# Delta rule: query turns early into two banks, bank pairs swapped from round 3, decays and blends moved within round 3

## The chip, the core and the metric

One core of one Trainium2 chip (trn2). The metric is the device time of one execution in microseconds. The kernel before takes 2794.0 us (median of 3 runs, 2793.98 to 2794.89).

## What is computed

The program is a two-part transformer block over 256 tokens (with 256 context tokens) in float32. The part that matters here is the bidirectional delta rule (RWKV-7) of the first block: 8 heads of 64 channels, two directions, a context scan followed by a latent scan.

```python
def rwkv_scan(s0, r, decay, k, v, kk, a, reverse, emit):
    def step(s, inp):
        w_t, k_t, v_t, kk_t, a_t = inp[:5]
        s_kk = jnp.einsum('bhvk,bhk->bhv', s, kk_t)
        s = (s * w_t[:, :, None, :]
             - s_kk[..., None] * (kk_t * a_t)[:, :, None, :]
             + v_t[..., None] * k_t[:, :, None, :])
        y = jnp.einsum('bhvk,bhk->bhv', s, inp[5]) if emit else None
        return s, y
```

Here `decay = exp(-exp(-softplus(-wl) - 0.5))`, `a = sigmoid(a0 + ...)` is the rate, and the key of each direction is `k * (1 + (a - 1) * k_a)`. The blend `a * k_a + (1 - k_a)` is the factor in that key.

## The kernel before

The function `delta` runs this scan in chunked form: the 512 tokens of each direction are cut in four steps of 128 tokens (two chunks of 64), both directions in one step. Steps 0 and 1 are the context, steps 2 and 3 the latents, which also give outputs. A step has 32 units (2 directions, 8 heads, 2 chunks), held as 16 units on two halves of the partitions, in 8 batches (`NG` = 8). For each unit a 64 x 64 triangular system is inverted by repeated squaring.

Every engine has its own program, and the order of work is written out by hand with semaphores. One step goes like this.

1. TensorE makes the pair matrices of the step (lines 826 to 832), VectorE masks them (1174, 1180, 1186). TensorE projects the next step's decay inputs (`project`), and ScalarE takes their sigmoid (1051).
2. **Rounds 0 to 5** (`square_round`, line 895) do the squaring. A round has four quarters (k = 0 to 3), each writing two PSUM banks, b = 2k and 2k + 1; `rbank` says which. In rounds 1 to 3 a quarter is 48 matmul records in the profile (a float32 matmul of the source shows as two), in round 4 it is 32, in round 5 it is 16. ScalarE copies the powers out of each bank (1085, in round 5 1100), VectorE adds the identity to the sums (1197, 1200, in round 5 a copy, 1195). ScalarE takes the banks in the order 0, 1, 2, ...; VectorE in the order 1, 0, 3, 2, .... On an even bank VectorE waits for ScalarE's copy, on an odd bank ScalarE waits for VectorE's sum.
3. Behind round 0: TensorE computes the next step's rates (`rates`) and the w products (846), ScalarE the rates' sigmoids (`gains`, 1060), VectorE the tails (`tails`, 1165 and 1166) and the copies of the w products (1222).
4. Behind round 1: `turn_tokens` transposes six tiles (861), rates b, keys k and queries q of each direction, into banks 4 to 7. ScalarE copies b and k (1096), VectorE the queries (`query_out`, 1210 and 1211, eight copies in all).
5. Behind round 2: TensorE computes the next step's cumulative log decays (`logs`, 794) into banks 4 and 5; ScalarE loads the Exp table and takes four Exp of them (`decays`, 1070); VectorE computes the eight blends (`blend`, 1129) into `tmp`. GpSimd (POOL) waits for the blends of a direction, multiplies them by the key (1034), and multiplies the rates by `kk` (1036).
6. After round 5: the solution (925), the chunk factors, the state's advance, and on VectorE the `operands` of the next step, which need the decays and POOL's products.

`emptied` is what TensorE waits for before a quarter writes its banks. In round 3, for banks 4 to 7, that is all of:

```python
pe.wait_ge(S["tok"], 4)
pe.wait_ge(S["tok_q"], 2)
pe.wait_ge(S["w_out"], 2)
if not last:
    pe.wait_ge(stages[step + 1]["decays"], 4)
```

(`tok`: ScalarE's copies of b and k; `tok_q`: VectorE's copies of the queries; `w_out`: the copies of the w products.) Every engine takes its instructions in order, so a waiting instruction holds all that stand behind it. The last step has no next step, and so no `rates`, `logs`, `decays`, `blend` or products.

Of the kernel before, what the change touches and what calls it, by code (L numbers as in the profile page):

```python
# [18 lines left out]
ALU = mybir.AluOpType  # L19
# [16 lines left out]
PAIRS = NH // 2  # L36
# [668 lines left out]
def delta(C, Z, W, B):  # L705
# [11 lines left out]
    bank = C.bank  # L717
# [4 lines left out]
    def tok(n, d):  # L722
        return slice(P * tile(n, d), P * tile(n, d) + P)
# [26 lines left out]

    xbank = lambda d, q, j: bank[(2, 3, 0, 1)[2 * q + j]]
    mbank = lambda d, j: bank[6 - 2 * d + j]
    rbank = lambda s, b: bank[b % 4 if s < 3 else b]
    batch = lambda b: slice(2 * groups[b - b % 2][1] + groups[b][0] * NH + b % 2,
                            2 * groups[b - b % 2][1] + groups[b][0] * NH + b % 2 + 3, 2)

# [2 lines left out]
        return c ^ (i & (s - 1) & 1) if s else c  # L759

    tbank = lambda t: bank[4 + t % 4]
    turns = [(d, what) for d in range(2) for what in ("b", "k", "q")]
    now = lambda n, i: (2 * n + i) % 3
    chunk = lambda i, d: i if d == 0 else 1 - i

    with nc.Block() as block:
        @block.tensor
        def _(pe):
# [18 lines left out]
            def logs(n):  # L787
                S = stages[n]
                for d, side in enumerate(SIDES):
                    pe.wait_ge(S["sig"], d + 1)  # L790
                    pe.wait_ge(stages[n - 1]["tok"], 4)
                    pe.wait_ge(stages[n - 1]["tok_q"], 2)
                    for p in range(PAIRS):
                        ins = pe.matmul(bank[4 + d][:, p * P:(p + 1) * P], W["sig"][:, d, p * P:(p + 1) * P],
                                        C.sq[side + "_in"], start=True, stop=True)
                    ins.then_inc(S["logs"], 1)

            for step in range(STEPS):
                S = stages[step]
# [64 lines left out]
                def taken(s, b):  # L864

                    if s < SQ:
                        pe.wait_ge(S["power"], s * NG + b + 1)
                    pe.wait_ge(S["summed"], s * NG + b + 1)

                def emptied(s, b):  # L870

                    if s < 3 and b >= 4:
                        taken(s, b - 4)
                    elif s in (1, 2) or s == 3 and b < 4:
                        taken(s - 1, b + 4)
                    elif s == 3:
                        pe.wait_ge(S["tok"], 4)
                        pe.wait_ge(S["tok_q"], 2)
                        pe.wait_ge(S["w_out"], 2)
                        if not last:  # L880
                            pe.wait_ge(stages[step + 1]["decays"], 4)

# [128 lines left out]
        @block.gpsimd  # L1011
        def _(pool):
            def whole(d):
                return ein[:, d, :, CH - 1 if d == 0 else 0:P:CH]

            pool.memset(SH[:, 0, :, :, :], 0.0).then_inc(stages[0]["zero"], 1)
            for step in range(STEPS):
                S = stages[step]
                if step:
                    pool.wait_ge(stages[step - 1]["state"], 4)  # L1020
                    pool.wait_ge(S["decays"], 4)
                else:
                    pool.wait_ge(S["first"], 4)
                for d in range(2):
                    for c in range(CC):
                        pool.tensor_tensor(FT[:, c, d, :, :], C.masks[:, 4, :].unsqueeze(1).broadcast_to([P, PAIRS, CH]),
                                           whole(d)[:, :, c:c + 1].broadcast_to([P, PAIRS, CH]), ALU.mult)\
                            .then_inc(S["whole"], 1)
                if step + 1 < STEPS:
                    after = stages[step + 1]  # L1030
                    pool.wait_ge(S["tails"], 4)
                    for d in range(2):
                        pool.wait_ge(after["rate"], PAIRS * (d + 1))
                        pool.tensor_tensor(B["kn"][:, d, :, :], tmp[:, d, :, :], Z["k"][:, :, tok(step + 1, d)], ALU.mult)\
                            .then_inc(after["keys"], 1)
                        pool.tensor_tensor(B["bb"][:, d, :, :], W["a"][:, d, :, :], W["kk"][:, :, tok(step + 1, d)], ALU.mult)\
                            .then_inc(after["keys"], 1)
                if step < 2:
                    continue
                pool.wait_ge(S["operands"], 2)  # L1040
                if step > 2:
                    pool.wait_ge(stages[step - 1]["y_state"], 2)
                pool.tensor_copy(ZT[:, :, :, :], qr[:, :, :, P:2 * P]).then_inc(S["queries"], 1)

        @block.scalar
        def _(act):
# [17 lines left out]
            def decays(n):  # L1064
                S = stages[n]
                for d in range(2):
                    act.wait_ge(S["logs"], d + 1)
                    act.wait_ge(stages[n - 1]["whole"], 4)
                    for dst, scale in ((ein, 1.0), (eneg, -1.0)):
                        act.activation(dst[:, d, :, :].rearrange("p a c -> p (a c)"), bank[4 + d][:, :], ACT.Exp,  # L1070
                                       scale=scale).then_inc(S["decays"], 1)

            for step in range(STEPS):
# [5 lines left out]
                for s in range(SQ):  # L1079
                    to, of = (slice(0, 2), slice(0, 2)) if s < SQ - 1 else (slice(3, 4), slice(2, 3))  # L1080
                    for b in range(NG):
                        act.wait_ge(S["round"], s * (NG // 2) + b // 2 + 1)
                        if b % 2:
# [1 line left out]
                        act.activation(MP[:, batch(b), to, :], rbank(s, b)[:, 0:384]  # L1085
                                       .rearrange("p (u a t) -> p u a t", u=2, a=3)[:, :, of, :], ACT.Copy)\
                           .then_inc(S["power"], 1)
                    if s == 2 and not last:
                        decays(step + 1)
                    if s == 0 and not last:  # L1090
                        gains(step + 1)
                    if s == 1:
# [27 lines left out]

        @block.vector
        def _(dve):
            def blend(n, d):
                S = stages[n]
                a = W["a"][:, d, :, :]
                dve.wait_ge(S["a"], d + 1)
                dve.wait_ge(stages[n - 1]["turned"], 3 * d + 1)
                for p in range(PAIRS):
                    dve.tensor_scalar(tmp[:, d, p, :], a[:, p, :], C.v["k_a"][:, p:p + 1],
                                      C.v["one_minus_k_a"][:, p:p + 1], ALU.mult, ALU.add).then_inc(S["rate"], 1)  # L1130

            def operands(n, d):
                S = stages[n]
                parts = lambda a: a.rearrange("p a (c t) -> p a c t", c=CC)
# [8 lines left out]
                if n >= 2:  # L1143
                    if n > 2:
                        dve.wait_ge(stages[n - 1]["queries"], 1)
                    dve.tensor_tensor(qr[:, d, :, P:2 * P], Z["r"][:, :, lat(n, d)], ein[:, d, :, :], ALU.mult)\
                       .then_inc(S["made"], 1)
                dve.wait_ge(S["keys"], 2 * d + 2)
                dve.tensor_tensor(kn[n][:, d, :, :], kn[n][:, d, :, :], eneg[:, d, :, :], ALU.mult)\
                   .then_inc(S["made"], 1)  # L1150
                dve.wait_ge(S["made"], (4 if n >= 2 else 3) * (d + 1))
                S.link(dve, dve.tensor_tensor(bb[n][:, d, :, :], bb[n][:, d, :, :], eneg[:, d, :, :], ALU.mult), "operands")

            first_operands(stages[0], dve, F, W["kk"], 1)
            for step in range(STEPS):
# [69 lines left out]
                for s in range(1, SQ):  # L1225
                    for b in range(NG):
                        advance_sums(s, b ^ 1)
                    if s == 1:
                        for d in range(2):
                            query_out(d)  # L1230
                    if s == 2 and not last:
                        for d in range(2):
                            blend(step + 1, d)
                for b in range(0, NG, 2):
                    advance_sums(SQ, b)
                if not last:
# [2957 lines left out]
```

## Time and profile before

| | us |
|---|---|
| median of 3 runs | 2794.0 |
| profiled execution | 2793.91 |
| its span | 2791.9 |
| the delta rule, from about 255 to 480 in the span | 225 |
| PE, DVE, ACT, POOL busy in the whole span | 2489.1, 1981.9, 1148.4, 689.9 |

Times are microseconds, unless marked ns. PE is TensorE's matmul side and PEld its weight loads; DVE is VectorE, ACT ScalarE, POOL GpSimd. A timeline row gives the start in the span, the length from the first start to the last end, the engine, the line of the kernel, the operation, the tiles written and read, the shape, and xN for N instructions in a row. In brackets stands how long the engine was idle ahead of the row and what ended that; "issue" means that it waited for nothing that the profile shows. Tile names can be those of another use of the same memory: `b_mp` is `MP`, `z_q` is `tmp`, `z_kb` holds `kn` and `bb`, `ring` holds `X`, `RQ` and more. Some matmul records can be missing.

### The profile page before, as it was taken

What the parts mean: (1) busy time and instruction counts of PE and PEld (TensorE: products, weight loads), DVE (VectorE), ACT (ScalarE), POOL (GpSimd) and SP (SyncE); (2) the same over time, 40 slices, a digit from 0 to 9 for tenths busy, and PEclk for the clock granted to TensorE, in tenths of its full rate; (3) what the DMA queues carried; (4) which work ended last, traced back from release to release, by engine and by line L of the source; (5) the groups of instructions that cost most, each with busy time, mean ns of one, the idle gap of its engine ahead of it and who ended that gap; (6) DMA issues with size and microseconds to landing.
All of it is one profiled execution on the core that took longest, in us unless ns stands there. A gap on an engine that the chain in (4) does not pass through costs nothing. (4 is left out here: it accounts for less than half of the span.)

```text
span 2791.9 us, 45377 instructions
## 1 busy us (share of the span) xinstructions
PE 2489.1 (89%) x18054; PEld 1761.3 (63%) x18054; DVE 1981.9 (71%) x4152; ACT 1148.4 (41%) x2255; POOL 689.9 (25%) x608
## 2 busy tenths in 40 slices
PE   7998877899999999999987778789999999777787
PEld 6997776788888899875543333359998555333333
DVE  5567876689999566677777777655667776777765
ACT  4246654378887545432221222235543222222222
POOL 0011110000015000034454444410002445444442
PEclk9999999999999999999999998999999999999989
DMA  8651001389998443679999999984367999999997
GB/s 322 253 212 32 5 4 53 124 320 369 376 372 320 173 164 136 269 306 421 421 417 421 421 421 421 421 325 150 138 241 274 421 421 420 421 421 422 421 422 297
DMA packets 123238, 835.49 MB, mean 299 GB/s; under 512 B 15562, under 2 KB 20844, under 8 KB 22676
## 3 DMA queue, kind: packets, MB, share of 16 engines
q0 software_dynamic: 77696, 563.91, 49.0%
q1 hardware_dynamic: 45332, 268.69, 25.2%
q8 instruction: 143, 2.34, 0.3%
q14 instruction: 67, 0.55, 0.1%
HBM read 831.23 MB, written 1.05 MB: 298 GB/s over the span
## 5 line engine op out<-in xcount | busy, mean ns | idle before, releaser
L3501 PE MATMUL bank<-uv_rows,z_o 128*128 128x512 f32 x872 | 426.3, 634 | 90.8 <-ACT z_o L3576 90.8
L3501 PEld LDWEIGHTS bank<-uv_rows,z_o 128*128 128x128 f32 x872 | 170.8, 201 | 317.8 <-issue 198.0
L3927 DVE CUSTOM_DVE_ANT_0 uv_rows<-uv_rows,ring 128x1024 f32<-128x1024 f32 x218 | 265.3, 1223 | 145.5 <-DMA uv_rows<-in_peer_uv,peer_index 145.3
L3361 POOL DMA_INDIRECT uv_rows<-in_peer_uv,peer_index x218 | 244.6, 1122 | 405.7 <-PE bank L3501 270.7
L3501 PE MATMUL bank<-query_weights,z_o 128*128 128x512 f32 x544 | 266.3, 638 | 51.7 <-ACT z_o L3576 51.7
L3568 ACT ACTIVATE peer_gelu<-peer_act 128x4 f32<-128x4 f32 (+1 forms) x138 | 28.3, 205 | 679.3 <-DVE peer_act L3927 679.3
L2048 DVE TENSOR_TENSOR moe_halves<-ring,moe_halves 128x1024 fp32r<-128x1024 f32 x240 | 285.6, 1221 | 28.2 <-ACT moe_halves L1966 25.9
L3501 PE MATMUL bank<-z_mg,z_o 128*128 128x512 f32 x528 | 247.3, 613 | 45.0 <-ACT z_o L3576 45.0
L3576 ACT ACTIVATE z_o<-square,peer_wts 128x128 f32<-128x128 f32 x512 | 164.7, 390 | 256.3 <-DVE peer_wts L3941 239.3
L1966 ACT ACTIVATE moe_halves<-ring 128x1024 fp32r<-128x1024 f32 x240 | 249.0, 1060 | 44.1 <-PE bank L154 41.3
L152 PE MATMUL bank<-x_halves,x_weights 128*128 128x256 f32 x800 | 231.2, 289 | 5.1 <-DVE x_nk L2994 2.4
L3501 PEld LDWEIGHTS bank<-query_weights,z_o 128*128 128x128 f32 x544 | 108.6, 204 | 199.4 <-issue 128.4
L3927 DVE CUSTOM_DVE_ANT_0 query_weights<-query_weights,ring 128x1024 f32<-128x1024 f32 x136 | 165.1, 1224 | 89.9 <-DMA query_weights<-in_peer_uv,peer_index 89.8
L3927 DVE CUSTOM_DVE_ANT_0 z_mg<-z_mg,ring 128x1024 f32<-128x1024 f32 x132 | 160.8, 1224 | 95.5 <-DMA z_mg<-in_peer_uv,peer_index 95.5
L154 PE MATMUL bank<-x_halves,x_weights 128*128 128x256 f32 x800 | 223.6, 279 | 0.0
L153 PE MATMUL bank<-x_halves,x_weights 128*128 128x256 f32 x800 | 223.6, 279 | 0.0
L2985 DVE TENSOR_TENSOR x_weights<-ring,x_weights 128x1024 fp32r<-128x1024 f32 x114 | 138.1, 1222 | 115.3 <-ACT x_weights L2813 114.8
L3501 PEld LDWEIGHTS bank<-z_mg,z_o 128*128 128x128 f32 x528 | 100.9, 195 | 177.4 <-issue 117.7
L3361 POOL DMA_INDIRECT query_weights<-in_peer_uv,peer_index x136 | 163.8, 1205 | 195.7 <-PE bank L3501 159.9
L3361 POOL DMA_INDIRECT z_mg<-in_peer_uv,peer_index x132 | 155.6, 1179 | 145.2 <-PE bank L3501 129.9
L2813 ACT ACTIVATE x_weights<-ring 128x1024 fp32r<-128x1024 f32 x112 | 118.1, 1056 | 147.3 <-PE bank L154 144.8
L152 PEld LDWEIGHTS bank<-x_halves,x_weights 128*128 128x128 f32 x800 | 151.4, 189 | 13.3 <-DVE x_weights L2978 3.0
(717 smaller groups left out, 5352.3 us busy)
## 6 DMA issues: line engine op xcount, KB each, us to landing
ring<-in_moe SPq DMA_DIRECT2D x96, 1024.0 KB, 7.0
ring<-in_w_in SPq DMA_DIRECT2D x80, 1024.0 KB, 5.1
ring<-in_mod_rows SPq DMA_DIRECT2D x16, 1024.0 KB, 4.9
ring<-in_w_out SPq DMA_DIRECT2D x12, 1024.0 KB, 9.2
ring<-in_mod_w SPq DMA_DIRECT2D x8, 1024.0 KB, 10.0
ring<-in_w_branch SPq DMA_DIRECT2D x8, 1024.0 KB, 8.0
query_weights<-in_peer_wq SPq DMA_DIRECT2D x8, 1024.0 KB, 11.6
ring<-in_peer_wq SPq DMA_DIRECT2D x6, 1024.0 KB, 5.0
```

The source lines that it names most:

```text
L152: pe.matmul(out, a[0], b[0], start=first, stop=False)
L153: pe.matmul(out, a[0], b[1], start=False, stop=False)
L154: return pe.matmul(out, a[1], b[0], start=False, stop=last)
L1966: act.activation(w2[:, p % 4, 0, :], C.ring[:, n % RING, COLUMNS[c]], ACT.Copy)\
L2048: dve.tensor_tensor(w2[:, p % 4, 1, :], C.ring[:, n % RING, COLUMNS[c]], w2[:, p % 4, 0, :].bitcast(F32), ALU.subtract).then_inc(S["low"], 1)
L2813: act.activation(w2[:, p % 4, 0, :], C.ring[:, n % TS, COLUMNS[c]], ACT.Copy).then_inc(S["high"], 1)
L2985: dve.tensor_tensor(w2[:, p % 4, 1, :], C.ring[:, n % TS, COLUMNS[c]], w2[:, p % 4, 0, :].bitcast(F32), ALU.subtract).then_inc(S["low"], 1)
L3361: pool.indirect_dma_start(out=row(j), out_offset=None, in_=A["peer_uv"], in_offset=bass.IndirectOffsetOnAxis(ap=index[:, g, k:k + 1], axis ...
L3501: ins = pe.matmul(bank[2 * t + c][:, :], diag_of(j), row(j)[:, D + c * 512:D + (c + 1) * 512], start=False, stop=last)
L3568: act.activation(gel[:, q % 2, 0:size], acts[:, g % 2, c:c + size], ACT.Gelu).then_inc(S["gelu"], 1)
L3576: ins = act.activation(diag_of(j0 + n), C.sq["ident"], ACT.Copy, scale=wts[:, q % 2, n:n + 1])
L3927: dve.tensor_tensor_reduce(u, u, xtok[:, t, :], 1.0, 0.0, ALU.mult, ALU.add, acts[:, g % 2, j % TOPK:j % TOPK + 1]).then_inc(S["dots"], 1)
```

## The change

- The six transposes behind round 1 go in the order b, k, q of direction 0, then q, b, k of direction 1. Turn t writes bank 4 + t % 4, so both queries are in banks 6 and 7, and b and k in banks 4 and 5. `token_turn(d)` is the count of turns at which b of direction d is turned.
- From round 3 on, batches 4 and 5 use banks 6 and 7, and batches 6 and 7 use banks 4 and 5. In round 3 the third quarter waits for the queries' copies and the w copies, the last quarter for the b and k copies and the decays of the next step.
- `logs` no longer waits for the queries' copies.
- ScalarE runs the next step's `decays` behind its copy of batch 5 in round 3, not behind round 2.
- VectorE runs the query copies of direction 0 behind round 1 and those of direction 1 behind round 2; it runs two blends after each two sums of round 3, not eight behind round 2.
- POOL makes both `bb` products as soon as the tails and the rates are there, and the `kn` products afterwards, each when its direction's blends are done. `operands` waits for the count that belongs to this order.

```diff
--- before.py
+++ after.py
@@ -750,7 +750,7 @@
 
     xbank = lambda d, q, j: bank[(2, 3, 0, 1)[2 * q + j]]
     mbank = lambda d, j: bank[6 - 2 * d + j]
-    rbank = lambda s, b: bank[b % 4 if s < 3 else b]
+    rbank = lambda s, b: bank[b % 4 if s < 3 else b ^ 2 if b > 3 else b]
     batch = lambda b: slice(2 * groups[b - b % 2][1] + groups[b][0] * NH + b % 2,
                             2 * groups[b - b % 2][1] + groups[b][0] * NH + b % 2 + 3, 2)
 
@@ -759,7 +759,8 @@
         return c ^ (i & (s - 1) & 1) if s else c
 
     tbank = lambda t: bank[4 + t % 4]
-    turns = [(d, what) for d in range(2) for what in ("b", "k", "q")]
+    turns = [(0, "b"), (0, "k"), (0, "q"), (1, "q"), (1, "b"), (1, "k")]
+    token_turn = lambda d: turns.index((d, "b")) + 1
     now = lambda n, i: (2 * n + i) % 3
     chunk = lambda i, d: i if d == 0 else 1 - i
 
@@ -789,7 +790,6 @@
                 for d, side in enumerate(SIDES):
                     pe.wait_ge(S["sig"], d + 1)
                     pe.wait_ge(stages[n - 1]["tok"], 4)
-                    pe.wait_ge(stages[n - 1]["tok_q"], 2)
                     for p in range(PAIRS):
                         ins = pe.matmul(bank[4 + d][:, p * P:(p + 1) * P], W["sig"][:, d, p * P:(p + 1) * P],
                                         C.sq[side + "_in"], start=True, stop=True)
@@ -873,10 +873,11 @@
                         taken(s, b - 4)
                     elif s in (1, 2) or s == 3 and b < 4:
                         taken(s - 1, b + 4)
+                    elif s == 3 and b < 6:
+                        pe.wait_ge(S["tok_q"], 2)
+                        pe.wait_ge(S["w_out"], 2)
                     elif s == 3:
                         pe.wait_ge(S["tok"], 4)
-                        pe.wait_ge(S["tok_q"], 2)
-                        pe.wait_ge(S["w_out"], 2)
                         if not last:
                             pe.wait_ge(stages[step + 1]["decays"], 4)
 
@@ -1030,10 +1031,12 @@
                     after = stages[step + 1]
                     pool.wait_ge(S["tails"], 4)
                     for d in range(2):
+                        pool.wait_ge(after["a"], d + 1)
+                        pool.tensor_tensor(B["bb"][:, d, :, :], W["a"][:, d, :, :], W["kk"][:, :, tok(step + 1, d)], ALU.mult)\
+                            .then_inc(after["keys"], 1)
+                    for d in range(2):
                         pool.wait_ge(after["rate"], PAIRS * (d + 1))
                         pool.tensor_tensor(B["kn"][:, d, :, :], tmp[:, d, :, :], Z["k"][:, :, tok(step + 1, d)], ALU.mult)\
-                            .then_inc(after["keys"], 1)
-                        pool.tensor_tensor(B["bb"][:, d, :, :], W["a"][:, d, :, :], W["kk"][:, :, tok(step + 1, d)], ALU.mult)\
                             .then_inc(after["keys"], 1)
                 if step < 2:
                     continue
@@ -1085,8 +1088,8 @@
                         act.activation(MP[:, batch(b), to, :], rbank(s, b)[:, 0:384]
                                        .rearrange("p (u a t) -> p u a t", u=2, a=3)[:, :, of, :], ACT.Copy)\
                            .then_inc(S["power"], 1)
-                    if s == 2 and not last:
-                        decays(step + 1)
+                        if (s, b) == (3, 5) and not last:
+                            decays(step + 1)
                     if s == 0 and not last:
                         gains(step + 1)
                     if s == 1:
@@ -1120,15 +1123,6 @@
 
         @block.vector
         def _(dve):
-            def blend(n, d):
-                S = stages[n]
-                a = W["a"][:, d, :, :]
-                dve.wait_ge(S["a"], d + 1)
-                dve.wait_ge(stages[n - 1]["turned"], 3 * d + 1)
-                for p in range(PAIRS):
-                    dve.tensor_scalar(tmp[:, d, p, :], a[:, p, :], C.v["k_a"][:, p:p + 1],
-                                      C.v["one_minus_k_a"][:, p:p + 1], ALU.mult, ALU.add).then_inc(S["rate"], 1)
-
             def operands(n, d):
                 S = stages[n]
                 parts = lambda a: a.rearrange("p a (c t) -> p a c t", c=CC)
@@ -1145,11 +1139,19 @@
                         dve.wait_ge(stages[n - 1]["queries"], 1)
                     dve.tensor_tensor(qr[:, d, :, P:2 * P], Z["r"][:, :, lat(n, d)], ein[:, d, :, :], ALU.mult)\
                        .then_inc(S["made"], 1)
-                dve.wait_ge(S["keys"], 2 * d + 2)
+                dve.wait_ge(S["keys"], d + 3)
                 dve.tensor_tensor(kn[n][:, d, :, :], kn[n][:, d, :, :], eneg[:, d, :, :], ALU.mult)\
                    .then_inc(S["made"], 1)
                 dve.wait_ge(S["made"], (4 if n >= 2 else 3) * (d + 1))
                 S.link(dve, dve.tensor_tensor(bb[n][:, d, :, :], bb[n][:, d, :, :], eneg[:, d, :, :], ALU.mult), "operands")
+
+            def blend(n, d, ps):
+                S = stages[n]
+                dve.wait_ge(S["a"], d + 1)
+                dve.wait_ge(stages[n - 1]["turned"], token_turn(d))
+                for p in ps:
+                    dve.tensor_scalar(tmp[:, d, p, :], W["a"][:, d, p, :], C.v["k_a"][:, p:p + 1],
+                                      C.v["one_minus_k_a"][:, p:p + 1], ALU.mult, ALU.add).then_inc(S["rate"], 1)
 
             first_operands(stages[0], dve, F, W["kk"], 1)
             for step in range(STEPS):
@@ -1225,12 +1227,10 @@
                 for s in range(1, SQ):
                     for b in range(NG):
                         advance_sums(s, b ^ 1)
-                    if s == 1:
-                        for d in range(2):
-                            query_out(d)
-                    if s == 2 and not last:
-                        for d in range(2):
-                            blend(step + 1, d)
+                        if s == 3 and b % 2 and not last:
+                            blend(step + 1, b // 4, range(b % 4 - 1, b % 4 + 1))
+                    if s in (1, 2):
+                        query_out(s - 1)
                 for b in range(0, NG, 2):
                     advance_sums(SQ, b)
                 if not last:
```

## Rows read from the trace of the kernel before

**Rows 1.** Waits of PE from 255 to 480: total us, times, longest us.

```profile
PE bank L895 <- issue: 10.0, 10, 2.2
PE bank L895 <- DVE b_mp L1200: 9.5, 6, 1.8
```

**Rows 2.** Timeline of PE, step 0, rounds 1 to 5.

```profile
269.98 1.64 PE L895 MATMUL bank<-b_mp 64*64 64x64 f32 x94
...
272.15 1.79 PE L895 MATMUL bank<-b_mp 64*64 64x64 f32 x96 [0.53 <-ACT b_mp L1085]
...
276.13 0.63 PE L861 MATMUL bank<-square,b_qr 128*128 128x128 f32 x4
276.69 1.64 PE L895 MATMUL bank<-b_mp 64*64 64x64 f32 x96
280.12 1.63 PE L895 MATMUL bank<-b_mp 64*64 64x64 f32 x96 [1.79 <-DVE b_mp L1200]
281.69 2.05 PE L794 MATMUL bank<-square,w_sig 128*128 128x128 f32 x16
283.67 1.64 PE L895 MATMUL bank<-b_mp 64*64 64x64 f32 x96
286.35 3.63 PE L895 MATMUL bank<-b_mp 64*64 64x64 f32 x192 [1.04 <-ACT b_eneg L1070]
290.18 0.41 PE L895 MATMUL bank<-b_mp 64*64 64x64 f32 x11 [0.20 <-ACT b_mp L1085]
291.81 2.37 PE L895 MATMUL bank<-b_mp 64*64 64x64 f32 x85 [1.21 <-issue]
```

**Rows 3.** Timeline of DVE, step 0.

```profile
275.45 0.42 DVE L1210 COPY ring<-bank 64x256 f32<-64x256 f32 x1 [0.45 <-PE bank L861]
...
278.96 1.09 DVE L1200 TENSOR_TENSOR b_mp<-bank,masks 128x256 f32<-128x256 f32 x3
...
281.11 1.70 DVE L1200 TENSOR_TENSOR b_mp<-bank,masks 128x256 f32<-128x256 f32 x4 [0.44 <-PE bank L895]
282.73 4.09 DVE L1129 TENSOR_SCALAR z_q<-w_a,vec 128x128 f32<-128x128 f32 x8
```

**Rows 4.** Timeline of ACT, step 0.

```profile
277.69 0.38 ACT L1085 ACTIVATE b_mp<-bank 128x256 f32<-128x256 f32 x1 [0.72 <-PE bank L895]
...
282.84 1.28 ACT L1070 ACT_TABLE_LOAD   x1
...
285.59 0.62 ACT L1070 ACTIVATE b_eneg<-bank 128x512 f32<-128x512 f32 x1
```

**Rows 5.** Timeline of POOL, step 0; the blends' line (ns min/median/max).

```profile
283.98 1.27 POOL L1034 TENSOR_TENSOR z_kb<-z_q,z_k 128x512 f32<-128x512 f32 x1 [23.84 <-DVE z_q L1129]
...
L1129 DVE TENSOR_SCALAR z_q<-w_a,vec x24: 334/341/1334, 282.7 to 388.4; 128x128 f32<-128x128 f32 x24
```

**Rows 6.** Timeline of PE, step 1, round 3 on.

```profile
335.48 3.39 PE L895 MATMUL bank<-b_mp 64*64 64x64 f32 x174 [1.02 <-ACT b_eneg L1070]
...
339.78 2.79 PE L895 MATMUL bank<-b_mp 64*64 64x64 f32 x114 [0.91 <-issue]
```

**Rows 7.** Timeline of PE, steps 2 and 3.

```profile
385.67 1.26 PE L794 MATMUL bank<-square,w_sig 128*128 128x128 f32 x9 [1.04 <-issue]
...
390.05 2.08 PE L895 MATMUL bank<-b_mp 64*64 64x64 f32 x126 [1.14 <-issue]
394.35 4.73 PE L895 MATMUL bank<-b_mp 64*64 64x64 f32 x142 [2.21 <-issue]
...
449.81 2.14 PE L895 MATMUL bank<-b_mp 64*64 64x64 f32 x126 [1.11 <-issue]
453.52 1.68 PE L895 MATMUL bank<-b_mp 64*64 64x64 f32 x81 [1.57 <-issue]
```

**Rows 8.** DMA from 255 to 480: queue, packets, MB, share of 16 engines.

```profile
q8 instruction: 53, 0.87, 1.6%
```

**Rows 9.** Busy PE, PEld, DVE, ACT, POOL in a window; granted clock; DMA share, GB/s.

```profile
394.70:398.00 3.30, 3.30 (x104) 3.30 (x99) 2.04 (x7) 1.95 (x7) 0.00 (x0) 0.50 0.02 5
```

## The prediction

> **What bounds the kernel now.** The change touches one block of the program, the delta-rule scan, about 255 to 480 us into the span; nothing outside is edited, and what follows starts when the block ends, so the block's gain or loss is the kernel's. The block runs four steps in a row. In each, TensorE (PE), ScalarE (ACT) and VectorE (DVE) hand PSUM banks to each other in six rounds (0 to 5), so I read PE's idle time first. In the view of waits its largest entries are 10.0 us of "issue" in 10 pieces and 9.5 us on DVE's sums in 6 pieces [rows 1].
>
> The timeline of PE in step 0 shows where they lie [rows 2]: 0.53 us in round 1, 1.79 in round 2 (waiting for DVE), 1.04 in round 3 (waiting for the Exp of the decays; step 1 has 1.02 there [rows 6]), and 1.21 of "issue" in round 4. DVE's timeline shows why round 2 waits [rows 3]: eight query copies (from 275.45 until 278.96, 3.51 us, 0.44 each) stand ahead of round 2's sums. Eight blends then hold DVE for 4.09 us from 282.73.
>
> **"Issue" is the supply of instructions.** The instruction queue moved 53 packets, 0.87 MB, in 225 us: 16.4 KB each [rows 8]. After such a pause PE runs 126 matmul records and pauses again [rows 7]. Step 2 restarts at 390.05 and 394.35 (4.30 apart), step 3 at 449.81 and 453.52 (3.71 apart). I take it that PE gets its program in blocks of about 128 matmuls, each fetched only when the one before is begun. Counting 128 records back from the restart at 291.81 through [rows 2] (16 logs and six times four transposes count as well) puts step 0's block starts near 276.6, 280.6, 284.4, 287.7 and 291.8: 3.3 to 4.1 apart, while 128 records alone take 2.2 us (126 in 2.14). So rounds 2 to 4 already run near the supply's pace, and an idle time removed there is only partly won.
>
> The Trainium skill, "Runtime: NRT & Kernel Launch", section "Instruction fetch mechanics", says that instructions come in 16 KiB blocks of 256 and that the cost of crossing into one is mostly hidden. The size agrees with the row; "hidden" does not, since the pauses are there. By that rule as it stands the gain in round 2 would be whole (1.3 us a step instead of about half), and the sum nearly 3 us lower.
>
> **The parts of the change**, in times of step 0.
>
> *Turns.* The same six transposes are issued; both queries now go to banks 6 and 7, keys and rates to 4 and 5. The third and fourth wait for DVE's copies of the w products, done long before (round 1 follows them). The ACT copies of direction 1 come one or two transposes later (0.44 us each); ACT has 0.72 us idle before its first copy of round 2 [rows 4]. Cost 0; uncovered it would be at most 0.45.
>
> *Query copies split.* Direction 0 stays behind round 1 (275.45 to 277.2), direction 1 goes behind round 2. Round 2's first results are ready at 277.69, so DVE is free. Round 2 then runs like round 1: its second half starts 2.27 us after its first (272.15 against 269.88, where the two records ahead of the row of 269.98 began), at 278.96 instead of 280.12. But it reaches the next block about 27 records in, at 279.4, and that block comes no sooner than 276.6 + 3.5 = 280.1. Round 2 ends at 281.2 instead of 281.75: 0.5 won. The logs, no longer behind the query copies, follow at once and take 2 us as before; round 3 starts at 283.15 instead of 283.67. Bounds: 0 (next block late) and 1.3 (no block limit).
>
> *Query copies of direction 1.* They follow round 2's sums (end 282.3) until 284.05. Round 3's first results are ready at 284.15 (1.0 us after its start, as 276.69 to 277.69 [rows 2, 4]). Cost 0.
>
> *Banks swapped.* The third quarter of round 3 (two banks) now goes to banks 6 and 7, so it waits for the query copies (284.05) and no longer for the decays: it starts at 284.8, not 286.35. The last quarter goes to 4 and 5 and waits for the decays. This is the step that decides.
>
> *Decays moved.* Before, the table load and four Exp run at once behind round 2's copies, 282.84 to 286.21 (3.37 us) [rows 4]; 1.04 of it is seen by PE. After, they stand behind ACT's copy of bank 5 of round 3. ACT's copies of odd banks wait for DVE's sum of that bank, and DVE has two blends behind each two banks. DVE: banks 1 and 0, 0.85 (1.70 for four [rows 3]); two blends, 0.5; banks 3 and 2, 0.85; two blends, 0.5; bank 5, 0.42. From 284.15 that is 287.27. ACT: 0.09 and 0.39 for the copy, 287.75; then 3.37 and a handover, 291.17; PE 0.14 later, 291.3. Before, the last quarter started 0.82 after 286.35, at 287.17. So it is **4.1 us late**, and PE, in order, can't begin round 4 meanwhile. Its third quarter is done at 285.6: 5.7 us of idle time. The decays' own users (POOL, the operands) come after round 5 and lose nothing more.
>
> *Blends.* One blend takes 0.34 us alone, and they follow each other in 0.25; the longest took 1.33 [rows 5]. So 4.09 - 8 x 0.25 = 2.1 us is lost in each eight, beside POOL's products of about 1.27 us each, of which the first starts at 283.98 and four follow each other [rows 5]. With POOL's first product (bb) moved up behind the tails (near 270 to 272.5, where DVE has only sums and copies out of PSUM), and the second (kn) started by the fourth blend, only the pair of blends behind bank 4 can be held, by up to 1.0 us, and it is behind the sum that ACT waits for. DVE saves 1 to 2 us, but from 288 on it waits for the last quarter; nothing is won. The last pair ends near 293.4, before round 4's last results, and kn 1.3 us later, well before the operands want it. Sums beside POOL keep 0.42 [rows 3, 5].
>
> The Trainium skill, "SBUF — State Buffer", section "SBUF: two separate sides", says that DVE and GpSimd share one pair of ports under an exclusive lock, so that one of them stands until the other is done. The 1.33 us agree. By it alone the change should gain 2 us in three steps.
>
> *Removed waits.* About six on PE per step, none of which ended late. 0.
>
> **From the last quarter to the end of round 5.** Round 4 fits between two block starts: before, 287.7 and 291.8. After, the first moves to 291.85 (+4.1), and the second comes one supply interval later, 3.4 to 4.1; before's own 4.1 gives +4.1, the short one +3.4. An idle time of 2.21 us in step 2 was followed by 3.3 us at granted clock 0.50 instead of 1.00, the 1.2 GHz level; 104 records took 3.30 there (32 ns each) where 126 take 2.14 (17 ns) [rows 7, 9]. With 5.7 us of idle time I expect that in steps 0 and 1 too. Most of it hides under the block interval (128 x 32 ns = 4.1 us), so I add 0.4 for each of the two; bounds 0 and 1.6 (104 x 15 ns).
>
> **Sum.** Step 0: +4.1. Step 1: round 3 began at 332.8 (335.48 less 1.02 and two quarters, 1.64); with half of round 2's 1.3 won it begins at 332.15, has its first results at 333.15, and the same chain of 7.15 us (284.15 to 291.3) puts the last quarter at 340.3; before it was at 335.48 + 0.82 = 336.3 [rows 6]: +4.0. Counted back from 339.78, a block begins just at that quarter; with some six waits a step gone from PE's program it moves a few instructions into it. Were it to stay ahead of the wait, the next block would be fetched meanwhile, and the step would lose 2.7 (340.3 and 126 records at 17 ns are 342.5, against 339.78). Step 2: the block at 385.67, in the logs, I leave where it is, so round 2 gains nothing. Round 3 begins 1.2 later (nine logs), has results at 387.86, and the last quarter comes at 395.0 instead of 390.55 (29 records into the block of 390.05): 4.45 late. Of that the pause of 2.21 us behind it [rows 7] covers as much, which leaves +2.3. The low clock, which now takes in the 97 records up to the next block (1.5 us more), adds about half of that: +3.0. Bounds 0.9 (round 2's 1.3 won after all) and 3.8. Step 3 has no decays, logs or blends: rounds 2 and 3 come 1.2 earlier and the blocks keep their distances: -1.2. Clock: +0.8. Together 4.1 + 4.0 + 3.0 - 1.2 + 0.8 = **+10.7**. The profiled execution took 2793.91 (span 2791.9), the median of the three runs is 2794.0; I forecast 2804.6. Bounds: 3.4 + 2.7 + 0.9 - 1.8 = +5.2 (step 3 wins its whole wait of 1.8), and 4.3 + 4.9 + 3.8 - 0.5 + 2 x 1.6 = +15.7 (blocks 4.3 apart).
>
> **Rivals.**
> *The decays don't decide (other side).* Place: PE's wait before the last quarter of round 3. If ACT's copies ran ahead, so that the decays ended before 285.6, 5.6 us sooner than I have it, round 3 would run through. Price: round 2's share of the gain (0.5, 0.6, 0, 1.2, limited by blocks) gives 2791.6, no measurable change; with the whole 1.3 in four steps and 1.0 of round 3 in two it is 7.2 us, 2786.8, faster. For it: PE's other waits in rounds 2 and 3 do get shorter, and the third quarter no longer waits for the decays. Against: each odd copy waits for DVE, whose blends can't go sooner. 0.07 for no change, 0.04 for faster.
> *The supply runs ahead in the long wait.* The pauses behind the wait (1.21, 0.91 in steps 0 and 1 [rows 2, 6]) would vanish, and step 2 would win its 1.3: 10.7 - 2.1 - 1.3 = +7.3, 2801.2. Against: step 2's pauses of 1.14 and 2.21 follow each other, so a pause leaves no supply in hand [rows 7]. 0.15. This is where the rule of the Trainium skill quoted above ("Runtime: NRT & Kernel Launch") would lead.
> *The low clock costs its whole.* 1.6 in steps 0 and 1 and 1.5 in step 2, instead of 0.8 and 0.7 in all: +10.7 + 3.2, 2807.8. For it: the idle time is 5.7 us long. 0.10.
>
> **Numbers.** My forecast has 0.64. What this kernel's measurement can tell from no change is about 0.2%, 5.6 us: slower means above 2799.6. That is 0.64 + 0.15 + 0.10 = 0.89; same 0.07; faster 0.04. The range runs from the lower bound, 2799.2, to the upper one, 2809.6, and a little beyond it, since the low clock may last longer after so long an idle time: 2811. It leaves out same and faster but for a sliver.
>
> **What would show it.** In PE's timeline of steps 0 to 2 round 2's wait falls from 1.8 to under 1.2; a wait for the decays of 5 to 6 us stands before the last quarter of round 3; blends show 0.25 apart, at most one pair long; the block restarts in round 4 come 3.4 to 4.1 after the one in round 3; granted clock 0.50 appears after the wait. Step 3 is 1 us or so shorter. I am wrong if the wait for the decays is under 2 us, or if the table load isn't behind the copy of bank 5.

## The result and the profile after

The changed kernel takes 2802.5 us (median of 10 runs, 2799.2 to 2805.4) against 2794.4 for the kernel before (10 runs, 2792.6 to 2798.4): a ratio of 1.0028, 95% interval 1.0019 to 1.0037. It is **8.1 us slower**; 10.7 were forecast, and the 2802.5 lie inside the stated range of 2799.2 to 2811. The profiled execution took 2802.38, its span 2800.6 (before 2793.91 and 2791.9), so the two traces differ by about as much as the medians.

PE's waits in the delta rule (columns as in [rows 1]; the window ends at 490, since the block ends later):

```profile
PE bank L896 <- ACT b_eneg L1073: 15.4, 3, 5.5
PE bank L896 <- issue: 7.2, 10, 1.4
PE bank L896 <- DVE b_mp L1202: 4.6, 6, 2.2
```

The wait for DVE's sums is halved (it was 9.5) and the pauses for instructions have shrunk (10.0), but a wait for the decays of 15.4 us stands there, in three pieces (5.46, 5.53 and 4.46). It was 2.1 before. Step 0's PE timeline says where (compare [rows 2]):

```profile
276.98 1.64 PE L896 MATMUL bank<-b_mp 64*64 64x64 f32 x96
279.13 0.80 PE L896 MATMUL bank<-b_mp 64*64 64x64 f32 x36 [0.51 <-DVE b_mp L1202]
280.48 1.21 PE L896 MATMUL bank<-b_mp 64*64 64x64 f32 x60 [0.56 <-issue]
281.62 2.05 PE L794 MATMUL bank<-square,w_sig 128*128 128x128 f32 x16
283.60 2.46 PE L896 MATMUL bank<-b_mp 64*64 64x64 f32 x144
291.53 6.15 PE L896 MATMUL bank<-b_mp 64*64 64x64 f32 x240 [5.46 <-ACT b_eneg L1073]
```

Round 2's wait is down to 0.51, as round 1's, and half of what that frees is at once taken by a pause for instructions (0.56). Three quarters of round 3 run through (144 records). The last one starts at 291.53; 291.3 was forecast. DVE and ACT up to there (compare [rows 3, 4]):

```profile
284.60 0.91 DVE L1202 TENSOR_TENSOR b_mp<-bank,masks 128x256 f32<-128x256 f32 x2 [0.28 <-PE bank L896]
285.43 0.59 DVE L1153 TENSOR_SCALAR z_q<-w_a,vec 128x128 f32<-128x128 f32 x2
285.94 0.74 DVE L1202 TENSOR_TENSOR b_mp<-bank,masks 128x256 f32<-128x256 f32 x2
286.60 0.59 DVE L1153 TENSOR_SCALAR z_q<-w_a,vec 128x128 f32<-128x128 f32 x2
287.11 0.75 DVE L1202 TENSOR_TENSOR b_mp<-bank,masks 128x256 f32<-128x256 f32 x2
287.78 1.10 DVE L1153 TENSOR_SCALAR z_q<-w_a,vec 128x128 f32<-128x128 f32 x2
```

```profile
286.44 0.66 ACT L1088 ACTIVATE b_mp<-bank 128x256 f32<-128x256 f32 x2 [0.64 <-DVE b_mp L1202]
287.62 0.39 ACT L1088 ACTIVATE b_mp<-bank 128x256 f32<-128x256 f32 x1 [0.52 <-DVE b_mp L1202]
288.02 1.28 ACT L1073 ACT_TABLE_LOAD   x1
...
290.77 0.62 ACT L1073 ACTIVATE b_eneg<-bank 128x512 f32<-128x512 f32 x1
```

ACT's copy of bank 5 waits 0.52 us for DVE's sum, which waits behind two pairs of blends; the table load follows at once, and the last Exp ends at 291.39, 0.14 before PE's last quarter starts. The third pair of blends takes 1.10 us in place of 0.59: POOL's first kn product runs at that time, the bb products have gone ahead.

```profile
270.02 2.51 POOL L1035 TENSOR_TENSOR z_kb<-w_a,ring 128x512 f32<-128x512 f32 x2 [9.82 <-ACT w_a L1063]
287.27 1.26 POOL L1039 TENSOR_TENSOR z_kb<-z_q,z_k 128x512 f32<-128x512 f32 x1 [14.74 <-DVE z_q L1153]
```

The granted clock falls at the wait (window rows, columns as in [rows 9]; the first row is of step 0, the second of step 1):

```profile
291.50:294.70 3.20, 3.17 (x120) 3.20 (x123) 1.50 (x6) 1.00 (x3) 0.06 (x1) 0.50 0.02 5
342.70:349.30 6.60, 5.52 (x183) 5.37 (x184) 2.86 (x11) 2.97 (x11) 1.27 (x1) 0.50 0.01 2
```

By the clock's record it stands at 0.50 from 291.5 to 294.9, from 342.7 (0.85 before PE goes on at 343.55) to 349.5, from 400.7 to 404.1 in step 2, and from 434.8 to 438.2 in step 3. The kernel before has 0.50 too, but elsewhere: from 353.6 to 357.0, 394.6 to 398.0 and 425.3 to 428.7.

Each step can be cut at three points of PE's timeline: the first transpose, the first record of round 3's last quarter, the first matmul of the solution (line 925, now 926).

| step | transposes to last quarter, before, after | last quarter to solution, before, after |
|---|---|---|
| 0 | 13.28, 17.37 (+4.09) | 6.81, 5.98 (-0.84) |
| 1 | 13.52, 17.16 (+3.64) | 5.93, 7.53 (+1.60) |
| 2 | 14.74, 17.64 (+2.90) | 8.40, 7.88 (-0.52) |

Step 3, from transposes to solution, goes from 19.77 to 18.46 (-1.31). Together that is +9.56; the stretches outside these differ by -1.12 in all, and step 3's solution starts at 466.31 in place of 457.87: +8.44.

### The profile page after: what moved, and what is told of

Its sections match the earlier page's. It is cut to its first block and busy times, and to the rows that moved or that the text cites. A ratio compares the mean times of both kernels' runs of the same rounds, so it can differ in the third digit from the quotient of the medians.

```text
span 2800.6 us, 45392 instructions
## 1 busy us (share of the span) xinstructions
PE 2497.7 (89%) x18054; PEld 1765.3 (63%) x18054; DVE 1977.9 (71%) x4152; ACT 1148.8 (41%) x2255; POOL 683.3 (24%) x608
## 5 line engine op out<-in xcount | busy, mean ns | idle before, releaser
L3501 PE MATMUL bank<-query_weights,z_o 128*128 128x512 f32 x544 | 257.2, 619 | 47.7 <-ACT z_o L3576 47.7
L3501 PE MATMUL bank<-z_mg,z_o 128*128 128x512 f32 x528 | 253.5, 626 | 41.2 <-ACT z_o L3576 41.1
L152 PEld LDWEIGHTS bank<-x_halves,x_weights 128*128 128x128 f32 x800 | 150.7, 188 | 13.7 <-DVE x_weights L2978 3.0
```

The lines of the kernel that those rows point to most:

```text
L152: pe.matmul(out, a[0], b[0], start=first, stop=False)
L3501: ins = pe.matmul(bank[2 * t + c][:, :], diag_of(j), row(j)[:, D + c * 512:D + (c + 1) * 512], start=False, stop=last)
```

## The experiments

**The decays put back.** In the changed kernel:

```diff
-                        if (s, b) == (3, 5) and not last:
-                            decays(step + 1)
+                    if s == 2 and not last:
+                        decays(step + 1)
```

> The changed kernel with the decays alone put back behind round 2's copies. Theory (the place of the decays is the whole loss): the wait for the decays of 5.5, 5.5 and 4.5 us before the last quarter of round 3 falls under 1 us in each step, and the kernel comes down from 2802.5 by 8 to 11 us, to 2791 to 2795; step 3 keeps its gain of 1.3. Rival (the split query copies, the swapped banks or the interleaved blends cost the time): 2799 or more.

Measured: 2791.7 against 2795.7 for the kernel before on the same chip, ratio 0.9985 (0.9976 to 0.9994). The wait before the last quarter is gone in its trace; 0.15 us is left, before the second row's matmuls:

```profile
284.07 2.46 PE L896 MATMUL bank<-b_mp 64*64 64x64 f32 x144
286.69 0.69 PE L896 MATMUL bank<-b_mp 64*64 64x64 f32 x30 [0.15 <-ACT b_eneg L1073]
288.74 1.96 PE L896 MATMUL bank<-b_mp 64*64 64x64 f32 x114 [1.35 <-issue]
```

So the place of the decays is the whole loss, 12 us between the two by their ratios (0.0043 of 2795), and the rest of the change is worth 4 us: this version is faster than both kernels. The largest entry of PE's waits is now the pauses for instructions, 12.5 us in 15 pieces, one of them the 1.35 us above. Two things of this trace: it is of the fastest of the version's 11 runs (2786.6), and its granted clock stays at 1.00 through the whole block. So the 12 us hold whatever the low clock cost, together with the waits.

**The decays at another bank.** In the changed kernel `(s, b) == (3, 5)` becomes `(3, 1)`.

> The changed kernel with the decays behind ACT's copy of bank 1 of round 3, not of bank 5. Theory (DVE's sums and blends delay the copy, and with it the decays): they start two copy pairs earlier, the wait before the last quarter falls from 5.5 to about 2.8 us, and the kernel by 5 to 8 us against the changed one, to 2794.5 to 2797.5, since the copies of banks 2 to 5 now stand behind the Exp. Rival (the low clock or the supply of instructions costs the time, not the length of the wait): within 2 us of 2802.5.

Measured: 2797.6, ratio 1.0004 (0.9995 to 1.0013), that is 5 us less than the changed kernel by the medians and 7 by the ratios. The waits fall to 7.8 us in three pieces, the first of 2.95:

```profile
289.32 4.42 PE L896 MATMUL bank<-b_mp 64*64 64x64 f32 x176 [2.95 <-ACT b_eneg L1073]
```

The granted clock is still at 0.50 behind each of these shorter waits, for 13.7 us in all, where the changed kernel has 13.6 at its three waits. So the 5 to 7 us come from the length of the waits and not from the clock; what the clock costs in either kernel this doesn't tell.

**The blends behind the sums.** In the changed kernel:

```diff
-                        if s == 3 and b % 2 and not last:
-                            blend(step + 1, b // 4, range(b % 4 - 1, b % 4 + 1))
+                    if s == 3 and not last:
+                        for d in range(2):
+                            blend(step + 1, d, range(PAIRS))
```

> The changed kernel with all eight blends behind round 3's last sum. Theory: the sum of bank 5 comes 1.0 us sooner (four blends of 0.25), so PE's wait falls from 5.5 to 4.4 to 4.6 us. The eight blends then stand ahead of round 4's sums (2.1 us and up to 1.0 beside POOL's product), so the end of a step moves by -0.5 to +1: 2801 to 2806. Rival (the blends between the sums are what costs the time): 2799 or less, half the loss gone.

Measured: 2807.3, ratio 1.0041 (1.0028 to 1.0055). The wait is 4.59 in step 0, as expected, but PE then waits 1.91 us for round 4's sums, which stand behind eight blends:

```profile
290.63 4.24 PE L896 MATMUL bank<-b_mp 64*64 64x64 f32 x176 [4.59 <-ACT b_eneg L1073]
296.77 3.59 PE L896 MATMUL bank<-b_mp 64*64 64x64 f32 x64 [1.91 <-DVE b_mp L1199]
```

I had the second effect too small (2807 against 2806 at most). The rival (2799 or less) falls: the interleaved blends aren't what costs.

**The decays moved alone.** In the kernel before, `decays(step + 1)` goes behind the copy of bank 3 of round 3: `if (s, b) == (3, 3) and not last`.

> The kernel before with one part of the change: the decays moved into round 3, behind ACT's copy of bank 3 (bank 5's can't be reached there, since the third quarter waits for the decays). Theory: the decays end near 291.8 in step 0 instead of 286.2, PE waits 6 to 7 us before the third quarter, and the time rises by 4.5 to 6 us in each of three steps, 14 to 18 in all, to 2808 to 2812. Rival (pauses for instructions behind the wait are absorbed by it): 3 to 4 a step, 2803 to 2806.

Measured: 2808.1 against 2795.7, ratio 1.0044 (1.0031 to 1.0058), +12.4. As a time that is the lower end of the theory (2808 to 2812); as a difference it lies between the theory (+14 to +18) and the rival (+9 to +12), and the waits say why:

```profile
PE bank L895 <- ACT b_eneg L1070: 18.2, 3, 6.5
PE bank L895 <- issue: 6.1, 9, 1.6
```

The decays' wait grows by 18.2 - 2.1 = 16.1 us, and the pauses shrink by 10.0 - 6.1 = 3.9; the difference is 12.2. A long wait does cover part of the pauses behind it. And the decays alone cost as much as the change loses by them (12.4 and 12).

**POOL's order alone.** In the kernel before the two bb products go ahead of the kn products, as in the change (with `keys` counted as there).

> The kernel before with one part of the change: POOL makes both bb products behind the tails, ahead of the blends. Theory (POOL's products beside the blends stretch them): the blends shrink from 4.09 us to 2.1 to 3.2 us a step, since only the first kn product still lies beside them. But round 3 then waits for the decays and the blocks of instructions, so of the 1 to 2 us a step little is won: 0 to 3 us in all, 2792.5 to 2795.5. Rival (DVE is what bounds rounds 3 and 4): 1 to 2 us in each of three steps, 2789.5 to 2792.5.

Measured: 2796.3 against 2796.3, ratio 1.0002 (0.9993 to 1.0011). Step 0's eight blends shrink by 1.0 us (4.09 before), and nothing is won that can be measured:

```profile
282.15 3.09 DVE L1131 TENSOR_SCALAR z_q<-w_a,vec 128x128 f32<-128x128 f32 x8
```

**The queries and banks alone, and the blends behind round 2.** The first is the kernel with the decays put back, with blends and POOL's order as before; the second has only the blends as before. Both run the blends behind `query_out(1)`:

```diff
-                        if s == 3 and b % 2 and not last:
-                            blend(step + 1, b // 4, range(b % 4 - 1, b % 4 + 1))
                     if s in (1, 2):
                         query_out(s - 1)
+                    if s == 2 and not last:
+                        for d in range(2):
+                            blend(step + 1, d, range(PAIRS))
```

> The kernel before with the new order of turns, the swapped banks and the split query copies; decays, blends and POOL's products stand as before. Theory: round 2's wait falls from 1.8 to 0.5 us in all four steps, but the blends (4.1 us) now end later, behind the second query copies; step 3 gains 1.1 to 1.3, steps 0 to 2 gain 0 to 1 each: 2792 to 2795, that is 0 to 3 above the kernel with the decays put back (2791.7). Rival (the query split gives the whole gain of that kernel): 2791.7 or less.

> The changed kernel with the decays behind round 2's copies and all eight blends behind round 2's second query copies, where DVE otherwise waits 1.43 us for ACT's first copy of round 3. Theory (interleaving the blends wins nothing once the decays are early): DVE ends round 3 about 1 us sooner than with interleaved blends, of which the blocks of instructions leave 0 to 0.5 a step: 2790 to 2792. Rival (interleaved blends are worth their place): 2793 or more.

Measured: 2793.7 (ratio 0.9987, 0.9978 to 0.9995) and 2792.3 (0.9986, 0.9977 to 0.9996). The first is in the expected 2792 to 2795, the second between theory (2790 to 2792) and rival (2793 or more), and neither decides. With 0.9985 for the kernel with the decays put back, the three can't be told apart. So the split query copies and swapped banks carry the gain, or most of it; what the place of the blends and POOL's order add is under the measurement. No run has the split copies without the swapped banks, so these two aren't separated.

**The supply of instructions.** First, in the kernel before, 32 more matmuls in round 2's wait, reading the identity and writing bank 7:

> The kernel before with 32 more 64x64 matmuls (64 records, about 1.1 us, half a block of instructions) in each step's round 2, in PE's wait of 1.8 us for DVE; they write a bank that is free then, and nothing reads them. Theory (PE gets its program in blocks of about 128 matmul records, at least 3.3 us apart): the later block starts come up to half an interval later, 0 to 1.8 us a step where the blocks have no slack: +2 to +6 in all, 2797 to 2801, with longer pauses of kind issue. Rival (the pauses have another cause and work inside a wait is free): within 1 us of before.

Measured: 2802.2, ratio 1.0019 (1.0009 to 1.0029), but for another reason. They took 3.83 us, twice the wait they were to fill:

```profile
278.68 3.83 PE L908 MATMUL bank<-square 64*64 64x64 f32 x63
```

All used one quarter of the array and wrote one and the same place. It tells nothing of the supply. The next spreads them over the four quarters, as the kernel's own do, and over two banks:

> The kernel before with 32 more 64x64 matmuls in round 2's wait of 1.8 us, as in e8, but spread over the four quarters of the array, so that they should take about 17 ns a record and 1.1 us in all (in e8 they took 57 ns a record, 3.6 us, longer than the wait). Theory (the program comes in blocks of about 128 matmul records at least 3.3 us apart): block starts behind them come later by up to half an interval, +0.5 to +2 us a step: +2 to +6 above before, though the matmuls themselves fit in the wait. Rival (pauses have another cause): within 1 us of before.

Measured: 2796.6 against 2795.1, ratio 1.0004 (0.9995 to 1.0013). That is below the +2 to +6 expected and, within the interval, what the rival says; it doesn't prove the rival either. In the trace (of the slowest of its 11 runs, 2800.1) they run at 17 to 18 ns a record; in step 0 they meet a pause of 1.55 us in the middle, which pushes round 2 on, but step 2, from transposes to solution, gets shorter by 1.9 us, which my sum had not foreseen.

Then, in the changed kernel, in the long wait for the decays:

```diff
+                        if (s, k) == (3, 3) and not last:
+                            taken(3, 1)
+                            for f in range(64):
+                                i, c = quads[f % 4]
+                                pe.matmul(bank[(0, 1)[i ^ c]][half(c), 0:CH], C.sq["ident"][half(i), P - CH * (1 - i) - CH:P - CH * (1 - i)],
+                                          C.sq["ident"][half(i), P - CH * (1 - i) - CH:P - CH * (1 - i)], start=True, stop=True)
                         emptied(s, 2 * k + 1)
```

and the same with 128.

> The changed kernel (8 us above before) with 64 more 64x64 matmuls, one block of 128 records, about 2.2 us, in PE's wait of 5.5 us for the decays in steps 0 to 2; they write two banks that are drained by then, and nothing reads them. Theory of the blocks: one more block fits in the wait, so the supply costs nothing. The low clock: PE is now idle for 3.3 us at most in one piece, so the granted clock stays at 1.00 in one or more of the steps where it fell; if the low clock costs what I added (0.4 to 1.6 us a step), the kernel is 1 to 4 us faster than the changed one, +4 to +7 above before; if it costs nothing, +8.

> As e10, with 128 more matmuls: two blocks, 256 records, about 4.4 us, which as work still end before the decays do. Theory of the blocks: two blocks more than before need at least 6.7 us (2 x 3.35), so the last quarter's block comes late: 1.5 to 3 us a step above e10, 4.5 to 9 in all. Rival (work inside a wait is free): within 1 us of e10.

Measured: 2803.3 with one block (ratio 1.0029, 1.0018 to 1.0040) and 2811.1 with two (1.0058, 1.0045 to 1.0072). One block costs nothing against the changed kernel (+8 was expected if the low clock costs nothing); the second costs 7.8 us, inside the expected 4.5 to 9, though its work of 2.2 us would end before the decays do. Its trace in step 0:

```profile
288.96 2.10 PE L910 MATMUL bank<-square 64*64 64x64 f32 x128 [1.83 <-issue]
292.41 1.67 PE L910 MATMUL bank<-square 64*64 64x64 f32 x97 [1.36 <-issue]
...
296.31 2.08 PE L896 MATMUL bank<-b_mp 64*64 64x64 f32 x126 [1.80 <-issue]
300.34 1.87 PE L896 MATMUL bank<-b_mp 64*64 64x64 f32 x69 [1.95 <-issue]
```

Four restarts, 3.45, 3.90 and 4.03 us apart, with 126 to 128 records from each to the next, at granted clock 1.00. The DMA records of the instruction queue in the same trace settle what PE waits for. One packet of 16,384 bytes belongs to each block: it starts 1.14, 1.60, 1.16 and 1.36 us after the four restarts, takes 0.9 to 1.3 us, and PE goes on with the next block 1.37 to 1.56 us after a packet's end. The fetch of a block thus begins only after PE has entered the one before, and the three parts add up to the 3.45 to 4.03 us: the blocks are shown.

With one block added, step 0 keeps its clock at 1.00 where the changed kernel fell to 0.50:

```profile
292.60:296.00 3.40, 2.67 (x155) 2.44 (x156) 1.95 (x7) 1.44 (x6) 0.72 (x1) 1.00 0.02 5
```

and the stretch from the last quarter to the solution is no shorter for it (6.58 us against 5.98), since a pause of 1.68 us comes instead. There the supply holds PE up at full clock, the matmuls at the low one. Step 1 differs: its clock is at 0.50 for 3.5 us in place of 6.8, and the same stretch takes 6.56 against 7.53.

## Why the prediction was right

*The forecast's way* was right: slower, inside the range, because the decays moved behind bank 5 become PE's wait before the last quarter of round 3. The chain from round 3's first results to that quarter was put at 7.15 us; in the trace it is 284.60 to 291.53, 6.93. Putting the decays back takes the whole loss away, and moving them alone makes it.

*The size* owes something to luck. Forecast and trace, part by part (a head is the stretch from the transposes to the last quarter, a tail the one from there to the solution):

| | head, forecast, measured | tail, forecast, measured |
|---|---|---|
| step 0 | +4.1, +4.09 | +0.4, -0.84 |
| step 1 | +4.0, +3.64 | +0.4, +1.60 |
| step 2 | +4.45, +2.90 | -1.45, -0.52 |
| step 3, whole | -1.2, -1.31 | |
| outside these | 0, -1.12 | |
| sum | +10.7, +8.44 | |

The forecast is 2.26 us above the trace, but the single misses are larger: the tails are off by -1.2, +1.2 and +0.9 us, step 2's head by -1.55 and the stretches outside by -1.12. That they partly cancel was luck; the heads of steps 0 and 1, which carry the loss, were not.

*Heads.* In steps 0 and 1 part of round 2's gain was lost to the blocks, as worked out (the restart at 280.48 against 280.1): round 3 starts 0.35 and 0.63 earlier after the first transpose, 0.5 and 0.65 were forecast. For step 1 the prediction took the old start of the last quarter as 336.3 by counting on at an even pace; the trace has 336.47. The step that failed is the block at 385.67, which I left where it was: in the changed trace it comes 8.6 us after the first transpose in place of 9.9, and round 3 starts 1.5 earlier. Step 2's head is 1.55 below the forecast, all that my lower bound had allowed and a little more.

*Tails.* The 3.4 to 4.1 us between blocks did not hold in step 0. The first 128 of the 240 records behind the wait take 3.41 us, 26.6 ns each, with the granted clock at 0.50, against 17 ns at 1.00 [rows 7]. By the count of 128, blocks begin at the 37th and the 165th, at 292.51 and 295.46, 2.95 us apart; the second block's packet ran from 292.66 to 293.57, so it was there in time, and the pause of 1.21 us is gone. In step 1 a pause of 0.22 is left of 0.91, but the low clock lasts 6.8 us, not 3.3, and the tail grows by 1.60. In step 2 the wait was to cover the whole pause of 2.21; the changed trace has pauses of 0.87 and 0.85 in its place.

*The second rival* ("the supply runs ahead"), with 2801.2, is nearer to the 2802.5 than my 2804.6. Its mechanism isn't there: the DMA records have one instruction packet at the start of each long wait (286.04, 337.30, 393.51) and the next only after PE goes on (292.66, 345.38, 402.24), so a wait leaves one block in hand and no more. But part of its price was paid: with that one block in hand, pauses right behind the wait shrink, as in the kernel with the decays moved alone (10.0 to 6.1).

*The low clock* came where forecast, at another price. In step 0 no cost of it is seen (5.98 us for the tail, against 6.58 at full clock with one block added). In step 1 about 1 us is an estimate from the kernel with one block in the wait (7.53 against 6.56 for the tail, with half of the low clock); the added block changes more than the clock there, so this isn't shown by itself.

*Step 3.* Forecast -1.2, measured -1.31. The second query copies, put at no cost for step 0, hold up its third quarter for 0.60 us (at 457.41), since no logs stand ahead of round 3 there. *Blends:* the loss beside POOL fell as forecast, to one pair per step (1.10, 1.11 and 0.78 us for two), and was worth nothing that can be measured; POOL's order alone shrinks step 0's blends by 1.0 us and leaves the time at 1.0002.

*The Trainium skill.* "Runtime: NRT & Kernel Launch", section "Instruction fetch mechanics", has crossing into a block mostly hidden. With two added blocks in a wait the blocks start 3.45 to 4.03 us apart where PE needs 2.1 for one, so each crossing costs a pause of 1.4 to 1.9 us, and here the measurement decides against it. What "SBUF — State Buffer", section "SBUF: two separate sides", says of the shared ports agrees with the third pair of blends, 1.10 us beside POOL's product and 0.59 without.

Left open: what the low clock costs by itself in step 1 (no run held the clock there at 1.00 with all else equal), why step 2's block came earlier (its packet started 2.0 us after the block before was entered, in place of 3.3), and where all of the 1.12 us outside the three stretches went. 0.76 of it lies between steps 1 and 2, where the kernel before has granted clock 0.50 from 353.6 to 357.0 and the changed one 1.00.

## What to carry to other kernels

When an action that another engine waits for is moved later in its own queue, count the whole chain in front of its new place, the partner engine's work between the copies too: here two pairs of blends on VectorE delayed an Exp on ScalarE that TensorE needed. A wait that is taken away is worth only what the next limit leaves; look at pauses that the profile calls "issue", count the instructions between them, and if the count is constant, compare with the packets of the instruction queue. Where PE waits for its program, a wait that is removed is won only in part (0.35 of 1.3 us in step 0's round 2), and more instructions can cost time even inside a wait; whether fewer would win some no run tried. Try each part of such a bundle alone: the query copies with the banks were worth about 4 us, the blends' place and POOL's order nothing that could be measured, and the decays cost 12.

## What the runs showed of the hardware that was not expected

- 63 matmul records of 64x64 on one quarter of the array, all into one place of one bank, took 3.83 us; spread over the four quarters of the array and two banks, 64 took 1.13 to 1.14 us where no pause fell among them. Quarters and places were changed together, so which of them counts isn't shown.
- A block of 128 records takes 2.10 us to run at granted clock 1.00. In the run with two added blocks, the packet with the next one starts 1.1 to 1.6 us after a block is entered, takes 0.9 to 1.3, and PE goes on 1.4 to 1.6 after its end: 3.45 to 4.03 us from block to block. Elsewhere the packet started up to 3.3 us after (step 2 of the kernel before). In the waits of 4.5 to 5.5 us of the changed kernel no second packet is fetched ahead.
- At granted clock 0.50 128 records take 3.41 us, and in step 0 the supply kept up with that: the tail took 5.98 us, against 6.58 at 1.00 with one block added.
- The granted clock fell at the waits of 5.46 and 5.53 us alike, but stood at 0.50 for 3.4 us in step 0 and for 6.8 in step 1.
